# Hybrid encoder layer on eight cores: x's first two tiles in one load, the constants behind the sixth weight unit, memory tiles with every second unit

**Profile.** One profiled execution on the slowest core, in us unless ns is written; L12 is line 12 of the kernel. 1 busy time (PEld: TensorE's weight loads), 2 busy tenths in 40 slices (PEclk: granted clock), 3 DMA queues, 4 the chain that ended last, 5 costly groups with the idle time before them and its releaser, 6 DMA issues.

```text
span 140.4 us, 2367 instructions; the slowest of 8 cores (138.8 to 140.4 us)
## 1 busy us (share of the span) xinstructions
PE 133.6 (95%) x798; PEld 114.7 (82%) x798; DVE 114.9 (82%) x263; ACT 99.1 (71%) x214; POOL 47.0 (33%) x39
## 2 busy tenths in 40 slices
PE   7969969999999999999999999999999999999992
PEld 7958838888888798987877989999988888878881
DVE  0158359988899999995998989999989998989453
ACT  4178086695999989958797988799777757945000
POOL 2000000007597877261035055890025382600000
DMA  3999999999999977244083273340761344000034
GB/s 89 196 299 303 287 364 316 358 222 347 315 283 330 356 222 198 90 149 147 11 243 114 88 197 127 133 148 6 194 236 27 141 149 154 0 0 0 0 122 177
DMA packets 8442, 25.06 MB, mean 178 GB/s; under 512 B 1200, under 2 KB 1968, under 8 KB 8432
## 3 DMA queue, kind: packets, MB, share of 16 engines
q1 hardware_dynamic: 8432, 24.93, 57.0%
HBM read 23.87 MB, written 1.05 MB: 178 GB/s over the span
## 4 chain that ended last, share of the span: by engine, by line
PE 69%; DVE 12%; DMA 8%; SPq 4%; issue 3%; ACT 2%; DVEq 0%; ACTq 0%
PE acc L1151 21%; PE acc L1133 12%; PE acc L1106 9%; PE acc L1118 8%; DMA raw<-in_w 8%; PE turn L1006 6%; DVE w_split L709 4%; PE sc L990 4%; PE acc L1177 3%; PE turn L1017 3%; SPq L445 2%; DVE gate L946 2%; PE sc L1000 1%; DVE x_tok L968 1%; SPq L429 1%
## 5 line engine op out<-in xcount | busy, mean ns | idle before, releaser
L709 DVE TENSOR_TENSOR w_split<-raw,w_split 128x1024 fp32r<-128x1024 f32 x34 | 41.2, 1215 | 5.3 <-ACT w_split L543 5.3
L543 ACT ACTIVATE w_split<-raw 128x1024 fp32r<-128x1024 f32 x35 | 36.6, 1052 | 5.8 <-DMA raw<-in_w 5.6
L1151 PE MATMUL acc<-xn,w_split 128*128 128x256 f32 x240 | 33.2, 288 | 0.2 <-DVE w_split L709 0.2
L1151 PEld LDWEIGHTS acc<-xn,w_split 128*128 128x128 f32 x240 | 30.2, 191 | 1.6 <-DVE w_split L709 0.6
L514 POOL TENSOR_TENSOR p_score<-p_score,rinv 128x512 f32<-128x512 f32 x12 | 18.0, 1500 | 35.3 <-DVE rinv L805 35.2
L1106 PE MATMUL acc<-w_split,xn 128*128 128x512 f32 x96 | 24.2, 397 | 2.6 <-ACT w_split L543 1.3
L1133 PE MATMUL acc<-w_split,y_split 128*128 128x512 f32 x96 | 24.3, 395 | 0.0
L1106 PEld LDWEIGHTS acc<-w_split,xn 128*128 128x128 f32 x96 | 17.2, 188 | 6.9 <-ACT w_split L543 1.5
L1133 PEld LDWEIGHTS acc<-w_split,y_split 128*128 128x128 f32 x96 | 17.3, 188 | 3.2
L598 ACT ACTIVATE p_score<-p_score,nmax 128x129 f32<-128x129 f32 (+1 forms) x40 | 16.4, 413 | 1.9 <-DVE nmax L776 1.9
L504 POOL TENSOR_TENSOR ur<-uvar,half 128x8 f32<-128x8 f32 (+1 forms) x8 | 14.8, 1858 | 5.2 <-DVE uvar L862 5.2
(11 more groups left out here) (108 smaller groups left out, 207.1 us busy)
## 6 DMA issues: line engine op xcount, KB each, us to landing
raw<-in_w SPq DMA_DIRECT2D x36, 512.0 KB, 5.7
x_tok<-in_x SPq DMA_DIRECT2D x2, 512.0 KB, 10.1
y<-in_memT SPq DMA_DIRECT2D x4, 256.0 KB, 9.6
gate<-in_mem SPq DMA_DIRECT2D x2, 512.0 KB, 10.1
gate<-in_xT SPq DMA_DIRECT2D x3, 320.0 KB, 9.5
out<-x_tok SPq DMA_DIRECT2D x3, 256.0 KB, 2.1
u_norm<-in_halo SPq DMA_DIRECT2D x1, 256.0 KB, 9.8
out<-x_tok SPq DMA_DIRECT2D x2, 128.0 KB, 1.8
```

The costliest lines, as they stand in the source:

```text
L543: act.activation(ws[:, j % W_RING, 0, :], raw[:, j % RAW_RING, :], ACT.Copy).then_inc(w_hi, 1)
L709: dve.tensor_tensor(ws[:, j % W_RING, 1, :], raw[:, j % RAW_RING, :], ws[:, j % W_RING, 0, :].bitcast(F32), ALU.subtract).then_inc(w_lo, 1)
L1151: last = pe.matmul(bank[:, j * TOK:(j + 1) * TOK], weights(n, b, slice(first_col + j * P, first_col + (j + 1) * P)), x_part(k, a, slice(0, ...
```

**Starting point.**

| what | us |
|---|---|
| median of three runs | 142.26 (141.91 to 142.32) |
| the profiled execution | 142.32 |
| its span on the slowest core (core 1) | 140.4 |
| spans of all cores | 138.8 to 140.4 |
| granted clock of all cores | 1.0 |
| TensorE / VectorE / ScalarE / GpSimd busy | 133.6 / 114.9 / 99.1 / 47.0 |

**Reference program.**

```python
def reference(x, mem, ...):
    mk, mv = jnp.split(rms_norm(mem, mem_norm_g) @ mem_w_kv, 2, axis=-1)      # 256 memory tokens, 4 heads of 64
    mk = rms_norm(mk.reshape(B, -1, MEM_HEADS, HEAD_DIM), mem_k_norm_g)
    u = rms_norm(x, norm_g[0]) @ a_w_in[0]                                    # x is 2048 x 1024
    u_mix, u_memq, u_gate = jnp.split(u, [A_IN, A_IN + MEM_WIDTH], axis=-1)
    y_mix = sliding_window_sink_attention(u_mix, ...)                         # 16 heads, 2 kv heads, window of 2 chunks of 64
    y_mem = memory_cross_attention(u_memq, mem_q_norm_g[0], mk, mv)
    y = jnp.concatenate([y_mix, y_mem], axis=-1) * jax.nn.silu(u_gate)
    return x + y @ w_out[0]

def sliding_window_sink_attention(u, qn_g, kn_g, sink):
    ...
    logits = jnp.einsum('bnqkgd,bnskd->bnkgqs', q, kb) * HEAD_DIM ** -0.5
    logits = logits - slopes[:, :, None, None] * dist
    m = jnp.maximum(jnp.max(logits, axis=-1, keepdims=True), sink_f)
    p = jnp.exp(logits - m)
    p = p / (jnp.sum(p, axis=-1, keepdims=True) + jnp.exp(sink_f - m))
    out = jnp.einsum('bnkgqs,bnskd->bnqkgd', p, vb)
```

**Patch.** x's tiles 0 and 1 come in one load (328 KB with the gains) instead of two, into the buffer that is later the keys'. The four constants are issued after unit 5 instead of after unit 2 and x's tiles 4 and 5. The four transposed memory tiles are issued with units 10, 12, 14 and 16 instead of 10 to 13, the two memory tiles in rows with units 15 and 17 instead of 14 and 15. All slot tables of the engines are replaced; ScalarE has 67 slots instead of 64, VectorE 82 instead of 83. Four of the tables are shown; the others change in the same manner, by some slots each.

```diff
-X_LOADS = ((0,), (1,), (2, 3), (4, 5), (6, 7))
+X_LOADS = ((0, 1), (2, 3), (4, 5), (6, 7))
+MEMT_WITH, MEM_WITH = (10, 12, 14, 16), (15, 17)
...
-MEM_STATS_AT = {26: 3, 29: 4}
-MEM_HI_AT = {15: 0, 16: 1, 17: 2, 23: 3, 24: 4, 28: 5, 35: 6, 36: 7}
+MEM_STATS_AT = {27: 3, 29: 4}
+MEM_HI_AT = {18: 0, 19: 1, 20: 2, 25: 3, 26: 4, 28: 5, 32: 6, 37: 7}
...
-X_HI_AT = {0: 0, 1: 1, 2: 2, 3: 3, 4: 4, 5: 5, 6: 6, 7: 7}
-FIRST_HI_AT = {0: 0, 1: 1}
+X_HI_AT = {0: 0, 1: 1, 3: 2, 4: 3, 5: 4, 6: 5, 7: 6, 8: 7}
+FIRST_HI_AT = {1: 0, 2: 1}
...
-V_EVEN_AT = 18
-ACT_SLOTS = 64
+V_EVEN_AT = 31
+ACT_SLOTS = 67
...
-MEM_LO_AT = {22: 0, 31: 1, 32: 2, 33: 3, 34: 4, 35: 5, 43: 6, 44: 7}
+MEM_LO_AT = {25: 0, 28: 1, 29: 2, 30: 3, 31: 4, 32: 5, 40: 6, 43: 7}
...
-BIAS_AT = {9: 2, 11: 1, 30: 0}
+BIAS_AT = {9: 2, 10: 1, 11: 0}
...
         def x_land(k, cols):
-            return gx_x0[:, 2 * KT + cols.start:2 * KT + cols.stop] if k == 0 else x_raw[:, k, cols]
+            if k >= len(X_LOADS[0]):
+                return x_raw[:, k, cols]
+            first = 2 * KT + k * (TOK + HALO)
+            return gx_x0[:, first + cols.start:first + cols.stop]
...
             load_x(0)
             load_unit(0)
+            load_unit(1)
             load_x(1)
-            load_unit(1)
+            load_unit(2)
             load_x(2)
-            load_unit(2)
+            load_unit(3)
             load_x(3)
+            load_unit(4)
+            load_unit(5)
             for dst, src in ((slope_dist[:], alibi), (ident[:], ident_d), (gn[:], gains), (snk[:], sink)):
                 sp.dma_start(dst, src).then_inc(const_full, 16)
-            load_unit(3)
-            load_x(4)
-            load_unit(4)
-            load_unit(5)
             load_unit(6)
             load_unit(7)
...
             for j in range(10, UNITS):
                 load_unit(j)
-                if 10 <= j < 14:
-                    i = j - 10
+                if j in MEMT_WITH:
+                    i = MEMT_WITH.index(j)
                     sp.dma_start(tile_pair(y, i), memT[:, i * 512:(i + 1) * 512]).then_inc(memT_full[i], 16)
-                if 14 <= j < 16:
-                    t = j - 14
+                if j in MEM_WITH:
+                    t = MEM_WITH.index(j)
                     if t == 0:
                         sp.wait_ge(x_lo, KT)
                     sp.dma_start(mem_tok[:, t, :], mem_d[t * P:(t + 1) * P, :]).then_inc(tok_full[3 + t], 16)
```

More of the change, by code:

```diff
@@ L65 @@
 PV_UNITS = [u for u in range(N_UNITS) if u < WIN_UNITS or (u - WIN_UNITS) % TILES == TILES - 1]
[L68 to L81, removed]
@@ L82 @@
-X_STATS_AT = {11: 0, 12: 1, 14: 2}
-MEM_STATS_AT = {26: 3, 29: 4}
-MEM_HI_AT = {15: 0, 16: 1, 17: 2, 23: 3, 24: 4, 28: 5, 35: 6, 36: 7}
-SQUARE_AT = {9: (KV, 0), 10: (KV, 1), 13: (Q0, 0), 14: (Q0, 1), 21: (Q1, 0), 22: (Q1, 1), 39: (MEM, 0), 41: (MEM, 1)}
-KEYS_HI_AT = {17: 0, 20: 1}
-Q_EVAC_AT = {24: (0, 0), 25: (0, 1), 33: (1, 0), 34: (1, 1)}
-MK_HI_AT = {49: 0, 50: 1}
-TANH_AT = {33: 0, 38: 1, 49: 2, 55: 3, 59: 4}
-Y_HI_AT = {48: 0, 52: 1, 57: 2, 61: 3, 62: 4}
-X_HI_AT = {0: 0, 1: 1, 2: 2, 3: 3, 4: 4, 5: 5, 6: 6, 7: 7}
@@ L92 @@
-FIRST_HI_AT = {0: 0, 1: 1}
-HALO_SQUARE_AT, VALUES_AT, HALO_VALUES_AT, MEM_VALUES_AT = 12, 14, 18, 45
-V_EVEN_AT = 18
-ACT_SLOTS = 64
[L97 to L101, removed]
@@ L102 @@
-LO_AT = {2: 1, 4: 2, 5: 3, 8: 4, 9: 5, 10: 6, 13: 7, 14: 8, 16: 9, 21: 10, 23: 11, 25: 12, 29: 14, 30: 15, 36: 16,
-         39: 17, 41: 18, 42: 19, 45: 20, 48: 21, 49: 22, 52: 23, 56: 24, 60: 25, 62: 26, 64: 27, 67: 28, 71: 29, 73: 30,
-         77: 31, 78: 32, 80: 33, 81: 34, 82: 35}
-MEM_LO_AT = {22: 0, 31: 1, 32: 2, 33: 3, 34: 4, 35: 5, 43: 6, 44: 7}
-SUMS_AT = {11: (KV, 0), 15: (KV, 1), 17: (Q0, 0), 19: (Q0, 1), 26: (Q1, 0), 27: (Q1, 1), 47: (MEM, 0), 54: (MEM, 1)}
-VARIANCE_AT = {14: (KV, 0), 16: (KV, 1), 20: (Q0, 0), 24: (Q0, 1), 27: (Q1, 0), 28: (Q1, 1), 51: (MEM, 0), 55: (MEM, 1)}
@@ L108 @@
[L108 to L114, removed]
-BIAS_AT = {9: 2, 11: 1, 30: 0}
-X_VAR_AT, HALO_X_VAR_AT, MEM_X_VAR_AT, HALO_SUM_AT = 14, 18, 39, 12
-HALO_VARIANCE_AT, HALO_NORM_AT, HALO_KEYS_AT, R_DIAG_AT = 18, 24, 26, 27
@@ L118 @@
[L118 to L123, removed]
+QK_AT = {54: 0, 57: 1, 61: 2, 69: 3, 74: 4, 79: 5, 86: 6, 90: 7, 103: 8, 105: 9, 109: 10, 114: 11}
+T_AT = {64: 0, 70: 1, 79: 2, 87: 3, 90: 4, 94: 5, 96: 6, 109: 7, 115: 8, 116: 9, 118: 10, 122: 11}
+PV_AT = {74: 0, 86: 1, 89: 2, 92: 3, 95: 4, 103: 5, 104: 6, 114: 7, 121: 9, 126: 11}
@@ new lines @@
+KEYS_AT = {38: 0, 45: 1}
+Q_AT = {50: (0, 0), 52: (0, 1), 71: (1, 0), 73: (1, 1)}
+MK_AT = {99: 0, 100: 1}
+HALO_AT, R_AT = 49, 62
+Y_HALF_AT = {37: 0, 43: 1, 45: 2, 46: 3, 47: 4, 52: 5, 55: 6, 58: 7, 63: 9, 66: 11}
+P_HI_AT = {31: 0, 33: 1, 40: 2, 44: 3, 45: 4, 46: 5, 48: 6, 56: 7, 59: 8, 60: 9, 61: 10, 64: 11}
+EXP_AT = {29: 0, 30: 1, 31: 2, 39: 3, 42: 4, 43: 5, 45: 6, 51: 7, 54: 8, 56: 9, 57: 10, 59: 11}
+HI_AT = {2: 1, 4: 2, 6: 3, 8: 4, 9: 5, 10: 6, 11: 7, 12: 8, 13: 9, 16: 10, 17: 11, 19: 12, 21: 13, 23: 14, 24: 15,
+         28: 16, 29: 17, 30: 18, 31: 19, 34: 20, 36: 21, 38: 22, 40: 23, 41: 24, 42: 25, 47: 26, 49: 27, 53: 28, 55: 29,
+         58: 30, 61: 31, 62: 32, 63: 33, 65: 34, 66: 35}
@@ new lines @@
+X_STATS_AT = {11: 0, 12: 1, 14: 2}
+MEM_STATS_AT = {27: 3, 29: 4}
+MEM_HI_AT = {18: 0, 19: 1, 20: 2, 25: 3, 26: 4, 28: 5, 32: 6, 37: 7}
+SQUARE_AT = {9: (KV, 0), 12: (KV, 1), 13: (Q0, 0), 15: (Q0, 1), 21: (Q1, 0), 22: (Q1, 1), 39: (MEM, 0), 44: (MEM, 1)}
+KEYS_HI_AT = {16: 0, 20: 1}
+Q_EVAC_AT = {23: (0, 0), 24: (0, 1), 34: (1, 0), 35: (1, 1)}
+MK_HI_AT = {49: 0, 50: 1}
+TANH_AT = {33: 0, 37: 1, 52: 2, 57: 3, 64: 4}
+Y_HI_AT = {48: 0, 53: 1, 59: 2, 64: 3, 66: 4}
+X_HI_AT = {0: 0, 1: 1, 3: 2, 4: 3, 5: 4, 6: 5, 7: 6, 8: 7}
@@ new lines @@
+FIRST_HI_AT = {1: 0, 2: 1}
+HALO_SQUARE_AT, VALUES_AT, HALO_VALUES_AT, MEM_VALUES_AT = 14, 14, 17, 44
+V_EVEN_AT = 31
+ACT_SLOTS = 67
+Z_AT = {36: 0, 37: 1, 58: 2, 59: 3, 63: 4}
+SCORE_AT = {28: 0, 32: 1, 34: 2, 40: 3, 43: 4, 48: 5, 52: 6, 54: 7, 62: 8, 66: 9, 68: 10, 72: 11}
+Y_ADD_AT = {48: 0, 51: 1, 53: 2, 55: 3, 57: 4, 65: 5, 69: 6, 71: 7, 77: 9, 79: 11}
+P_LO_AT = {36: 0, 40: 1, 47: 2, 52: 3, 54: 4, 56: 5, 57: 6, 69: 7, 72: 8, 74: 9, 75: 10, 77: 11}
+RECIP_AT = {33: 0, 35: 1, 39: 2, 46: 3, 50: 4, 52: 5, 54: 6, 64: 7, 66: 8, 68: 9, 70: 10, 73: 11}
@@ new lines @@
+LO_AT = {2: 1, 4: 2, 6: 3, 8: 4, 9: 5, 11: 6, 12: 7, 13: 8, 16: 9, 19: 10, 20: 11, 21: 12, 26: 14, 27: 15, 33: 16,
+         35: 17, 38: 18, 41: 19, 42: 20, 44: 21, 45: 22, 48: 23, 49: 24, 52: 25, 59: 26, 61: 27, 67: 28, 69: 29, 72: 30,
+         76: 31, 77: 32, 79: 33, 80: 34, 81: 35}
+MEM_LO_AT = {25: 0, 28: 1, 29: 2, 30: 3, 31: 4, 32: 5, 40: 6, 43: 7}
+SUMS_AT = {11: (KV, 0), 14: (KV, 1), 16: (Q0, 0), 18: (Q0, 1), 23: (Q1, 0), 24: (Q1, 1), 49: (MEM, 0), 53: (MEM, 1)}
+VARIANCE_AT = {13: (KV, 0), 15: (KV, 1), 17: (Q0, 0), 19: (Q0, 1), 24: (Q1, 0), 27: (Q1, 1), 52: (MEM, 0), 54: (MEM, 1)}
@@ new lines @@
+NORM_AT = {17: (KV, 0), 19: (KV, 1), 22: (Q0, 0), 23: (Q0, 1), 31: (Q1, 0), 33: (Q1, 1), 55: (MEM, 0), 56: (MEM, 1)}
+KEYS_LO_AT = {20: 0, 21: 1}
+MK_LO_AT = {59: 0, 60: 1}
+SILU_AT = {40: 0, 45: 1, 63: 2, 75: 3, 78: 4}
+Y_LO_AT = {61: 0, 66: 1, 72: 2, 77: 3, 80: 4}
+X_LO_AT = {0: 0, 1: 1, 3: 2, 4: 3, 5: 4, 6: 5, 7: 6, 8: 7}
+FIRST_LO_AT = {1: 0, 2: 1}
+BIAS_AT = {9: 2, 10: 1, 11: 0}
+X_VAR_AT, HALO_X_VAR_AT, MEM_X_VAR_AT, HALO_SUM_AT = 13, 17, 37, 15
+HALO_VARIANCE_AT, HALO_NORM_AT, HALO_KEYS_AT, R_DIAG_AT = 19, 21, 22, 20
@@ L124 @@
+RBC_AT, LAST_PROD_AT = 34, 79
+DVE_SLOTS = 82
+POWER_AT = {0: (KV, 0), 1: (KV, 1), 2: (Q0, 0), 4: (Q0, 1), 5: (Q1, 0), 6: (Q1, 1), 12: (MEM, 0), 13: (MEM, 1)}
+P_NORM_AT = {6: 0, 7: 1, 8: 2, 9: 3, 10: 4, 11: 5, 12: 6, 15: 7, 16: 8, 17: 9, 18: 10, 19: 11}
+POOL_LO_AT = {4: 13}
 PROD_AT = {13: 0, 14: 1, 18: 2, 19: 3}
-X_POWER_AT, HALO_X_POWER_AT, MEM_POWER_AT, HALO_POWER_AT = 0, 2, 7, 2
+X_POWER_AT, HALO_X_POWER_AT, MEM_POWER_AT, HALO_POWER_AT = 0, 3, 9, 3
 POOL_SLOTS = 20
```

**After the run.** The kernel now needs 0.71% less time.

| | us |
|---|---|
| before, median of nine runs | 142.28 (141.85 to 143.54) |
| after, median of nine runs | 141.03 (140.34 to 141.97) |
| ratio after / before, 95% interval | 0.9929 (0.9901 to 0.9957) |
| profiled execution after | 140.53, span 138.6 on its slowest core (core 3), 137.7 to 138.6 over all |

The kernel became 0.7% faster.

What follows compares the result with a forecast made beforehand. TensorE was taken to bound the kernel nearly everywhere, with only its idle time at the start removable. 142.26 us less 1.1 net gain plus 0.1 for new stalls was given as 141.2 us, range 140.2 to 142.6.

Steps and rivals of the forecast that it cites:

- The first cause: Before the fourth weight unit: constants queued ahead make TensorE idle 1.26 us; moving them out recovers 1.3 us.
- The wait at the fourth unit: Fourth unit split by about 17.5 us, before TensorE asks at 17.8; 1.3 of 1.26 + 0.3 us goes.
- The constants' cost: In the queue before the fourth unit: 266 KB take 0.9 us at 307 GB/s, 1.0 to 2.0 with short rows.
- The later start: At unit 0: 160 KB more of x ahead costs up to 0.5 us, taken as 0.2 with one issue fewer.
- The full queue: From 20 to 46 us: memory tiles leaving free about 2 us of transfer, weights keep their lead; small stalls cost 0.1 us.
- VectorE gets its work earlier: In the stretch where VectorE is busy 10.99 of 12 us: its work arrives earlier too; no separate size given.
- Reordering splits cannot shorten that: TensorE's bound nearly everywhere, idle 0.06 us from 20 to 46 us: reordering splits and memory loads cannot shorten it.
- The other side: VectorE's and ScalarE's fixed lists wait for something late: two 1 us waits give 143.1 us; chance of slower 0.19.

**Why the prediction was right.**

The forecast was 141.2 us for a measured 141.03, faster, by the removal of a wait at the fourth weight unit. (Its own sum, 142.26 - 1.1 + 0.1, is 141.26.) The first cause is right. That the total is right too is in part luck: the sum holds terms that were too small and that cancel, one step of it failed, and one claim in it was wrong. The stages named here are those of TensorE's products: Q1 is the second query stage, G0 the first gate stage. Where nothing else is said, a number is the mean of eight cores.

- **The wait at the fourth unit.** Forecast: with the constants out of its way the unit comes in time, worth 1.3 us. Shown: the unit is split at 14.2 us instead of 18.0 on the slowest core, the wait is gone on all seven cores that had one (0.28 to 1.63 us, 1.26 on the slowest), and the stretch from the first weight matmul to Q1 falls from 25.95 us to 23.98. The term is 1.97 us, 2.15 on the slowest cores (26.10 to 23.96). What the forecast missed there are delays too short to be listed as waits: on the slowest core the group behind the wait was stretched by a late rounding error by 0.45 us (2.00 for 1.55; the forecast counted 0.3 and then took 1.3 for both), the wait of 1.26 us moved that group by 1.43 (to 19.09 from 17.66, where it would have followed), and the second group took 0.2 us more (1.77 for 1.55).
- **The constants' cost.** Forecast 1.0 to 2.0 us for 266 KB. Putting them back into the changed kernel delayed the unit by 1.9 us (16.2 against 14.2, medians of eight cores), where 304 GB/s would make it 0.9. The forecast put the surplus down to short rows. The Trainium skill, "DMA: Bandwidth & Descriptors", section "Specifications", puts the smallest transfer for the full rate at 512 B. Two of the four constants have rows of 16 and 32 B, but the trace does not show the surplus in them: in the kernel before (core 1) their 256 packets took 9 ns each, 0.14 us over 16 engines, and all packets of the constants together 1.05 us. Another reason stood untested: SyncE took 0.4 to 0.8 us for each of these issues, for 2 KB as for 196 KB, 2.8 to 2.9 us for the four, so that the fourth unit was issued at 6.55 and 6.61 us where two cores of the changed kernel issue it at 3.87 and 4.10. Which of the two makes the surplus stays open.
- **The later start.** Forecast +0.2 us for the 160 KB of x put ahead of the first unit. The first weight matmul came 0.48 us later, at 7.46 instead of 6.98, and not at all on the slowest core (8.12 and 8.13). Net of this, Q1 begins 1.49 us earlier.
- **The full queue.** Forecast: weights keep their lead because memory tiles leave the stretch, 0.1 us for small new waits, and VectorE gets its work earlier. This step failed. TensorE now reaches the transposes of the keys before VectorE has normalized them, which needs the statistics of x's second token tile, and that tile lands at about 30 us behind all that the queue carries, as it did before. Between the start of Q1 and that of G0 it cost 0.64 us more than before in the profiled execution (13.11 against 12.47), where 12.0 us is the stage without a wait. With half of each token tile loaded first (and the statistics taken from that half alone) the wait was gone on seven of eight cores, the stage took 12.00 to 12.03 us on them, and the median core's span fell by a further 0.85 us. The size of the 0.64 is less sure than its cause: with the memory tiles' loads alone put back, which changes nothing that is issued ahead of 25.8 us, the stage took 12.54 us. The memory tiles played no part: the median span was 138.1 against 138.0 us there.
- **"Reordering splits cannot shorten that".** Wrong: from G0 on, the kernel took 90.66 us instead of 91.25, 90.66 also with the new tables under the old loads, and 91.18 to 91.28 in every kernel with the old tables. Two waits of TensorE went, 0.3 us for the low part of a probability tile and 0.2 us for a weight split at G0's start. The trace of before had both in its list of waits.
- **The other side.** Forecast as the rival: a fixed list that waits for something late, 143.1 us. Such waits came, at other places than named and with less weight. TensorE waits up to 0.5 us at the keys' transposes. VectorE waits 0.05 to 1.36 us for the moved constants near 20 us and did not before; where that wait grew to 1.99 and 2.99 us, on two cores of the kernel with the memory loads put back, TensorE waited in turn and those cores lost 1.0 and 1.5 us.

**The main cause.** The wait for the fourth weight unit went, and new slot tables let most of that gain reach the end. The change is -1.44 us over the mean core: +0.48 at the start, -1.97 up to Q1, +0.64 at the keys, -0.59 behind G0. Neither half brings it alone:

- Moving the constants alone: 142.33 us, a ratio of 0.9993 (0.9946 to 1.004), the median span 0.45 us shorter.
- The new loads under the old tables begin Q1 1.17 us earlier and give 0.99 us back before G0: 142.14 and 142.33 us, the median span 139.3 against 139.4.
- The new tables under the old loads: 142.03 us in one execution, whose slowest core had a mean clock of 0.988. There ScalarE splits x's second tile, a load of its own, ahead of the first weights; the first weight matmul comes at 8.22 us, and 15 of 38 cores lost part of their clock. On the other 23, whose first weights came early, the median span was 138.6 us against 139.4 before and 138.0 after the change: up to 0.8 of the 1.4 us.

So the forecast named a true cause that by itself pays little here. The tables pay more, and with the new loads the start is early enough to keep the clock on nearly all cores (2 of 72 dipped after the change). Which of the tables' entries does it is shown for the two waits behind G0 only. Two entries of VectorE's list moved by hand (the keys' normalization ahead of a sum and of the halo's variance) changed one wait for another, 1.15 us at the next weight split, and no time (142.16 us).

**What to carry to other kernels.**

Taking a wait out at the front of a kernel whose engines walk fixed lists can move the whole front to the next thing that is late; before counting the gain, look for the load that is needed next and ask when it lands. Here that is a token tile: issued 2.4 us earlier into a full queue, it was used only 0.25 us earlier (29.67 us). Small constants cost more than their bytes: 266 KB in four loads put off the next unit by 1.9 us. Put them behind the first loads that the matmuls need, and look which engine waits for them there. Cut every core at the same few matmuls before comparing two traces; the slowest core alone hid the later start, and each stage without any wait (here 23.98, 12.0 and 90.66 us) gives the floor that a change can reach.

**What the runs showed that was not expected.**

The start has an edge: where the first weight unit comes late, TensorE's clock can fall. Core 4 of the kernel with half token tiles stopped its warm-up matmuls at 6.25 us and waited 2.16 us for the first weights. Its windows (the window and its length; busy us of PE, PEld, DVE, ACT and POOL; the granted clock; the DMA share; GB/s):

```profile
6.00:8.00 2.00, 0.25 (x3) 0.06 (x1) 0.30 (x2) 0.27 (x1) 0.00 (x0) 1.00 0.92 271
8.00:9.00 1.00, 0.59 (x1) 0.50 (x2) 0.61 (x1) 1.00 (x3) 0.00 (x0) 0.68 0.96 292
9.00:10.00 1.00, 1.00 (x4) 0.80 (x3) 0.75 (x3) 0.90 (x1) 0.00 (x0) 0.50 0.97 336
10.00:11.00 1.00, 1.00 (x4) 0.81 (x3) 1.00 (x1) 0.79 (x2) 0.00 (x0) 0.50 1.12 299
```

From 9 to 11 us the granted clock is 0.50, the lower of the two levels, and the first six matmuls take 2.93 us instead of 1.65 in the changed kernel. The start to Q1 took 25.49 us there against 23.95 to 24.28 on the other seven, so 1.5 us for that core, and with them the time of the kernel: 139.4 us of span where the others had 136.9 to 138.0. In the kernel before no profiled core fell, and in twenty further executions one core did (0.988); of the change's nine timed executions, two (141.61 and 141.49 us) had a core with a mean clock of 0.987 or 0.988 as the slowest. The new tables under the old loads, with the first weight matmul at 8.22 us in the mean, were hit most: 15 of 38 cores. The Trainium skill, "TensorE: Matmul & The Clock Gate", Part 1, names the same two states, 1.2 GHz for an idle array and 2.4 GHz for a busy one. The wait alone does not decide it: in the changed kernel, core 3 waited 2.05 us and kept its clock, while a core of the new tables under the old loads lost it after 1.77 us.
